# One transfer instead of two for eight of an expert stage's 96 weight loads

## The chip, the cores and the metric

The kernel runs on one core of a Trainium2 chip. The metric is device time in microseconds (us). An execution consists of the profiled span, from the first to the last instruction, and a little time around it.

## The reference

A transformer block with a mixture of experts is followed by a second block. Only the experts matter here: 512 tokens, width 1024, 16 experts, each of which takes the 64 tokens that rank it highest.

```python
a = silu(einsum("becd,edf->becf", xg, w_gate)) * einsum("becd,edf->becf", xg, w_up)
yo = einsum("becf,efd->becd", a, w_down) * gates[..., None]
```

Each expert has three matrices (`w_gate`, `w_up`, `w_down`) of 1024 x 1024 float32, 4 MB each, so the stage reads 48 matrices, 192 MB in units of 2^20 bytes. Every weight is used for one matrix product with 64 tokens.

## The kernel before

**Pairs and units.** The 16 experts are worked on in 8 pairs, numbered p = 0 to 7. Each matrix is cut into two half matrices of 512 rows (q = 0, 1). A half matrix is 2 MB, 16 KB in each of 128 partitions. A pair has 12 of them, 96 in all. They are numbered g = 0 to 95 in the order of use: for each pair the four of gate, the four of up and the four of down, and in each four the first halves of both experts, then the second halves. A half matrix in turn has two parts, a = 0 and 1, of 1 MB each (8 KB in each partition).

**Slots.** There are ten places in the on-chip memory, and g goes to slot g modulo 10. Slots 0 to 3 are the tiles `raw`, `ew_f`, `ew_a`, `ew_e`, slots 4 and 5 are `ew_c`, 6 and 7 are `ew_b`, 8 and 9 are `ew_d` and `ew_g`. So g = 0 to 9 are loaded ahead of the stage, and from g = 10 on a load has to wait until its slot has been read. These later loads are called refills here.

**Steps on PE.** `expert_step(p, w, q, ...)` at L1088 is one of four steps q of one of the three products w (0 gate, 1 up, 2 down) of a pair. It reads one part of two half matrices, one of each expert, in 16 instructions, and at its end gives the signal ("mu", p, w, q). Before it starts it waits for the landing of the part that it reads. Step 0 and 1 read parts 0 and 1 of the first two units, steps 2 and 3 those of the next two. Around the steps PE turns the hidden activations (L1115), scatters the pair before into the residual (L1128) and gathers the tokens of the next pair (L1063).

**Loads on SP.** All weight loads are issued by SP in one written order, on one hardware queue. `expert_load(g, a, b)` at L3074 loads parts a to b - 1 of unit g. A refill first waits for the last step that reads what it overwrites:

```python
if g >= ESLOTS:
    o = g - ESLOTS
    done(sp, ("mu", o // EUNITS, o % EUNITS // 4, 2 * (o % 4 // 2) + b - 1))
sp.dma_start(dst, src).then_inc(ew_in[LANDED[(g, a)][0]], 16)
```

Most refills are whole (a = 0, b = 2). The eight units in `HALVES` are loaded in two transfers each, and two neighbours are interleaved: part 0 of g, part 0 of g + 1, part 1 of g, part 1 of g + 1.

```python
for g in range(ESLOTS, EPAIRS * EUNITS):
    if g not in HALVES:
        expert_load(g, 0, 2)
    elif HALVES.index(g) % 2 == 0:
        for a in range(2):
            for e in range(2):
                expert_load(g + e, a, a + 1)
```

`cuts(g)` tells which transfers a unit consists of, and the table `LANDED` gives the semaphore and the count that mean that a part is there. Two parts of a unit in one transfer share one semaphore and land together.

Near the end of the stage two more loads run: the 1 MB matrix `keys` of the next stage, issued on ScalarE's queue (L1868) as soon as ("mu", 7, 1, 3) is given, and at the same signal SP's next load, a 1 MB part of `w_in_2`, behind the last experts.

Of the kernel before, what the change touches and what calls it, by code (L numbers as in the profile page):

```python
# [86 lines left out]
SCRATCH = 32  # L87


HALVES = (10, 11, 12, 13, 92, 93, 94, 95)  # L90


def cuts(g):

    return [(0, 1), (1, 2)] if g in HALVES else [(0, 2)]

# [57 lines left out]
def build(nc, t, out):  # L154
    with ExitStack() as ctx:
# [2838 lines left out]
        def _(sp):  # L2994
# [79 lines left out]
            def expert_load(g, a, b):  # L3074

                p, w, q, e = g // EUNITS, g % EUNITS // 4, g % 4 // 2, g % 2
                dst = expert_slot(g, a, b).rearrange("p q n -> p (q n)")
                src = experts[w][2 * p + e, q][:, a * 8 * UC:b * 8 * UC]
# [4 lines that stand above are left out]
# [13 lines left out]
# [5 lines that stand above are left out]
# [110 lines left out]
```

How the kernel before makes its waits and increments, by code:

```python
        @block.tensor  # L597
# [5 lines left out]
            def tile(free):  # L603
                b = n_tile[0] % NB
                n_tile[0] += 1
                if pending[b] is not None:
                    pe.wait_ge(*pending[b])
                pending[b] = free
                marks.tile = bank[b]
                return bank[b]
# [1 line left out]
            def flush():  # L613
                for b in range(NB):
                    if pending[b] is not None:
                        pe.wait_ge(*pending[b])
                        pending[b] = None
# [7 lines left out]
            def unit(u, kt=8):  # L625
                pe.wait_ge(w_lo_ready, u + 1)
                return [dense(w_slot(u, h), kt) for h in (True, False)]
# [1 line left out]
            def dense_tiles(u, name, m0, n, rhs, free, kt=8, ready=None, first=0, count=2):  # L630
                w = unit(u, kt)
                for i in range(first, count):
                    o = tile(free(m0 + i))
                    for k in range(kt):
                        if ready is not None and i == 0 and m0 == 0:
                            pe.wait_ge(ready[0], ready[1] + k + 1)
                        ins = mm3(o[:, 0:n], [x[:, k, i * P:(i + 1) * P] for x in w],
                                  [x[:, k, 0:n] for x in rhs], k == 0, k == kt - 1)
                    mark(ins, (name, m0 + i))
                marks.at[("unit", u)] = marks.at[(name, m0 + count - 1)]
# [12 lines left out]
            H = [H_hi, H_lo]
            pe.wait_ge(ones_set, 1)
            pe.wait_ge(consts_in, 16 * N_CONST)
```

## Time and profile before

| | us |
|---|---|
| median of 3 runs | 1891.04 |
| lowest and highest of them | 1889.45, 1892.95 |
| profiled execution, time | 1891.11 |
| its span | 1889.3 |
| TensorE (PE) busy | 1846.1 (98%) |
| VectorE (DVE) busy | 977.5 (52%) |
| ScalarE (ACT) busy | 624.3 (33%) |
| mean granted clock of TensorE, of full speed | 0.994 |

The expert stage runs from about 746 us to 1187 us of the span. A high busy share of PE is a mean over the whole kernel, and it does not say which resource sets the end of one stage. In this stage PE's matrix products stand beside loads of 427 GB/s.

### The profile page before, as it was taken

To read this page: it belongs to the slowest core of one execution; us is meant where nothing else is said; L and a number is where in the kernel's file an instruction comes from. 1 tells how busy PE (TensorE), PEld (TensorE's weight loads), DVE (VectorE), ACT (ScalarE), POOL (GpSimd) and SP (SyncE) were. 2 spreads that over 40 slices of the span, in tenths; PEclk is the share of its full clock that TensorE was granted. 3 is DMA by queue.
4 is the path that set the end of the run, shared out by engine and by line. 5 is a ranking of instruction groups with operands and counts; after the bars stand their busy time and mean duration, and the time that the engine had idled before them with its cause. 6 is when DMAs were issued, how large, how long until landed. Compare 5 with 4: busy or idle time off the path is not lost.

```text
span 1889.3 us, 22908 instructions
## 1 busy us (share of the span) xinstructions
PE 1846.1 (98%) x9724; PEld 1347.4 (71%) x9724; DVE 977.5 (52%) x1416; ACT 624.3 (33%) x909; POOL 0.2 (0%) x4
## 2 busy tenths in 40 slices
PE   7999999999999999999999999999999999999998
PEld 5788766688898786343443433797888779988898
DVE  6644255543554533222222322757755789777675
ACT  5322344433244421211112111444442345343331
POOL 0000000000000000000000000000000000000000
PEclk9999999999999999999999999999998999999999
DMA  6233211032244517999999999323321223333331
GB/s 186 90 92 108 68 51 37 23 93 89 90 134 135 199 45 301 427 427 427 429 427 427 428 427 411 109 75 88 89 68 45 81 76 108 103 103 101 101 112 45
DMA packets 136006, 324.82 MB, mean 172 GB/s; under 512 B 7505, under 2 KB 118369, under 8 KB 122465
## 3 DMA queue, kind: packets, MB, share of 16 engines
q1 hardware_dynamic: 135760, 322.32, 46.0%
q8 instruction: 77, 1.26, 0.3%
q10 hardware_dynamic: 144, 1.05, 0.1%
q14 instruction: 25, 0.20, 0.0%
HBM read 321.25 MB, written 2.10 MB: 171 GB/s over the span
## 4 chain that ended last, share of the span: by engine, by line
PE 84%; DMA 6%; DVE 5%; ACT 3%; issue 1%; SPq 0%; DVEq 0%; ACTq 0%
PE bank L621 18%; PE bank L623 18%; PE bank L622 18%; PE bank L1104 14%; DMA ew_g<-in_w_exp_up 2%; DMA ew_b<-in_w_exp_up 2%; DMA ew_f<-in_w_exp_up 2%; PE bank L1128 2%; PE bank L815 2%; PE bank L791 1%; PE bank L1063 1%; DVE w_lo L2130 1%; PE bank L1304 1%; ACT w_hi L1586 1%; PE bank L795 1%
## 5 line engine op out<-in xcount | busy, mean ns | idle before, releaser
L621 PE MATMUL bank<-H_hi,w_hi 128*128 128x512 f32 (+2 forms) x992 | 375.5, 379 | 4.7 <-DVE H_lo L2130 3.0
L622 PE MATMUL bank<-H_lo,w_hi 128*128 128x512 f32 (+2 forms) x992 | 369.9, 373 | 0.0
L623 PE MATMUL bank<-H_hi,w_lo 128*128 128x512 f32 (+2 forms) x992 | 369.9, 373 | 0.0
L2130 DVE TENSOR_TENSOR w_lo<-raw,w_hi 128x2048 fp32r<-128x2048 f32 (+2 forms) x110 | 209.7, 1919 | 222.1 <-ACT w_hi L1586 210.1
L621 PEld LDWEIGHTS bank<-H_hi,w_hi 128*128 128x128 f32 x992 | 186.2, 188 | 55.5 <-issue 14.9
L623 PEld LDWEIGHTS bank<-H_hi,w_lo 128*128 128x128 f32 x992 | 186.2, 188 | 36.3
L622 PEld LDWEIGHTS bank<-H_lo,w_hi 128*128 128x128 f32 x992 | 186.3, 188 | 35.1 <-issue 1.0
L1586 ACT ACTIVATE w_hi<-raw 128x2048 fp32r<-128x2048 f32 x74 | 141.1, 1907 | 129.7 <-PE bank L623 121.9
L2511 DVE SCALAR_TENSOR_TENSOR SG<-bank,gs,SG 128x512 f32<-128x512 f32 x16 | 11.3, 746 | 207.8 <-PE bank L1104 207.8
L621 PE MATMUL bank<-C_hi,w_hi 128*128 128x512 f32 x160 | 65.4, 409 | 3.7 <-DVE C_lo L2183 3.7
L622 PE MATMUL bank<-C_lo,w_hi 128*128 128x512 f32 x160 | 63.9, 399 | 0.0
L623 PE MATMUL bank<-C_hi,w_lo 128*128 128x512 f32 x160 | 63.9, 399 | 0.0
L1871 ACT ACTIVATE AT<-bank 128x512 f32<-128x512 f32 x16 | 9.6, 597 | 147.9 <-PE bank L1115 147.8
L2060 ACT ACTIVATE p<-bank 128x256 f32<-128x256 f32 x42 | 16.2, 385 | 124.8 <-PE bank L623 124.8
L2130 DVE TENSOR_TENSOR chunk_lo<-TK,chunk_hi 128x512 fp32r<-128x512 f32 x56 | 35.6, 687 | 41.8 <-ACT chunk_hi L1835 41.5
L1104 PE MATMUL bank<-ew_b,XG 128*64 128x512 f32 x224 | 49.4, 593 | 4.7 <-DMA ew_b<-in_w_exp_up 4.7
L1104 PE MATMUL bank<-ew_c,XG 128*64 128x512 f32 x224 | 49.4, 593 | 1.6 <-DMA ew_c<-in_w_exp_up 1.6
L621 PE MATMUL bank<-FF_hi,w_hi 128*128 128x512 f32 x128 | 50.6, 395 | 0.0
L622 PE MATMUL bank<-FF_lo,w_hi 128*128 128x512 f32 x128 | 50.6, 395 | 0.0
L623 PE MATMUL bank<-FF_hi,w_lo 128*128 128x512 f32 x128 | 50.6, 395 | 0.0
L1104 PE MATMUL bank<-ew_d,XG 128*64 128x512 f32 x96 | 44.0, 612 | 2.7 <-DMA ew_g<-in_w_exp_up 2.7
L1104 PE MATMUL bank<-raw,XG 128*64 128x512 f32 x96 | 43.8, 611 | 2.7 <-DMA ew_f<-in_w_exp_up 2.7
(555 smaller groups left out, 3777.6 us busy)
## 6 DMA issues: line engine op xcount, KB each, us to landing
raw<-in_w_in SPq DMA_DIRECT2D x36, 1024.0 KB, 5.6
raw<-in_w_ff SPq DMA_DIRECT2D x32, 1024.0 KB, 5.7
ew_b<-in_w_exp_up SPq DMA_DIRECT2D x8, 2048.0 KB, 27.3
ew_c<-in_w_exp_gate SPq DMA_DIRECT2D x8, 2048.0 KB, 27.6
ew_c<-in_w_exp_up SPq DMA_DIRECT2D x6, 2048.0 KB, 29.4
ew_b<-in_w_exp_gate SPq DMA_DIRECT2D x6, 2048.0 KB, 23.4
raw<-in_w_mem_kv SPq DMA_DIRECT2D x8, 1024.0 KB, 5.7
ew_d<-in_w_exp_up SPq DMA_DIRECT2D x4, 2048.0 KB, 26.9
```

Of the source, the lines that this page charges most:

```text
L621: pe.matmul(o, lhs[0], rhs[0], start=first, stop=False, **kw)
L622: pe.matmul(o, lhs[0], rhs[1], start=False, stop=False, **kw)
L623: return pe.matmul(o, lhs[1], rhs[0], start=False, stop=last, **kw)
L791: pe.matmul(o[h][:, :], qn[:, h, c], kn[:, h, :], start=True, stop=False)
L795: mark(pe.matmul(o[h][:, :], qr[r, c], kr[r, :], start=False, stop=True), ("sc", t, h, i))
L815: ins = pe.matmul(bank[7][:, c:c + P], vt[:, h, j, :], pt[:, h, j, :], start=(j == 0), stop=(j == TT - 1))
L1063: ins = pe.matmul(bank[4 + half][:, :], OH[:, tt, :], part[c % 3][:, :], start=(tt == 0 and part is chunk_hi), stop=(tt == TT - 1 and part ...
L1104: ins = pe.matmul(acc[half][r, :], lhs[:, k, r], views[e][:, j, half * S:(half + 1) * S], start=(k == 0), stop=(k == KT - 1))
L1128: ins = pe.matmul(o[:, :], part[:, m * P:(m + 1) * P], OT[:, p % 2, :], start=(part is YO_hi), stop=(part is YO_lo))
L1304: ins = pe.matmul(o[:, i * P:(i + 1) * P], a[r, hp, o0 + cp * P:o0 + (cp + 1) * P], b[r, hp, cp * P:(cp + 1) * P], start=True, stop=True)
L1586: act.activation(w_slot(u, True), raw[:, u % RAW, :], ACT.Copy).then_inc(w_hi_ready, 1)
L2130: return dve.tensor_tensor(out=dst, in0=src, in1=hi_part.bitcast(F32), op=ALU.subtract)
```

## The change

The tuple `HALVES` becomes empty. `cuts` then gives one transfer for each unit, and the loop over the refills takes its first branch each time. So units 10 to 13 and 92 to 95 are loaded whole, in order, and each waits for the later of the two steps that its two parts waited for. Whoever reads part 0 of such a unit waits for the whole.

```diff
-HALVES = (10, 11, 12, 13, 92, 93, 94, 95)
+HALVES = ()
```

## Rows read from the trace of the kernel before

**Rows 1.** Windows of 12 us over the stage, whole core.

```profile
core 0: us, PE busy (x) PEld busy (x) DVE busy (x) ACT busy (x) POOL busy (x), PEclk, DMA share, GB/s
762.00:774.00 12.00, 12.00 (x60) 3.98 (x58) 0.00 (x0) 2.55 (x3) 0.00 (x0) 1.00 1.02 430
...
1158.00:1170.00 12.00, 12.00 (x49) 5.39 (x50) 3.38 (x6) 0.60 (x1) 0.00 (x0) 0.87 1.01 421
```

**Rows 2.** Chain that ended last, over the stage: start us, us, what.

```profile
788.60 3.58 PE bank L1104 x16
...
1061.60 37.43 DMA ew_g<-in_w_exp_up
...
1122.28 35.48 DMA ew_f<-in_w_exp_up
...
1157.90 8.61 PE bank L1104 x32
...
1171.66 13.88 PE bank L1104 x64
```

**Rows 3.** SP's queue in order of time, first refills: start us, us, what.

```profile
750.20 0.33 SPq L3082 DMA_DIRECT2D raw<-in_w_exp_down  x1
...
753.63 0.33 SPq L3082 DMA_DIRECT2D raw<-in_w_exp_down  x1
754.00 0.43 SPq L3082 DMA_DIRECT2D ew_f<-in_w_exp_down  x1
...
762.50 0.44 SPq L3082 DMA_DIRECT2D ew_e<-in_w_exp_gate  x1
...
787.41 0.43 SPq L3082 DMA_DIRECT2D ew_g<-in_w_exp_up  x1
...
798.71 0.33 SPq L3082 DMA_DIRECT2D raw<-in_w_exp_down  x1
```

**Rows 4.** DMA issues at 692.69, 750.20, 754.00, 762.50, 787.41: KB, us to landing.

```profile
raw<-in_w_exp_gate SPq DMA_DIRECT2D x1, 2048.0 KB, 8.2
...
raw<-in_w_exp_down SPq DMA_DIRECT2D x1, 1024.0 KB, 5.0
...
ew_f<-in_w_exp_down SPq DMA_DIRECT2D x1, 1024.0 KB, 9.6
...
ew_e<-in_w_exp_gate SPq DMA_DIRECT2D x1, 1024.0 KB, 11.1
...
ew_g<-in_w_exp_up SPq DMA_DIRECT2D x1, 2048.0 KB, 15.7
```

**Rows 5.** Window of 1 us before the first refill's data, columns as in rows 1.

```profile
750.00:751.00 1.00, 1.00 (x8) 0.42 (x6) 0.00 (x0) 0.00 (x0) 0.00 (x0) 1.00 0.04 16
```

**Rows 6.** Last loads: SP's last issue, its landing, the landing of keys.

```profile
1145.58 4.25 SPq L3082 DMA_DIRECT2D ew_c<-in_w_exp_down  x1
...
ew_c<-in_w_exp_down SPq DMA_DIRECT2D x1, 1024.0 KB, 34.6
...
raw<-in_keys ACTq DMA_DIRECT2D x1, 1024.0 KB, 10.5
```

**Rows 7.** PE in order of time: start us, us, what, [idle before it <-releaser].

```profile
1030.39 7.09 PE L1104 MATMUL bank<-ew_c,XG 128*64 128x512 f32 x32 [1.63 <-DMA ew_c<-in_w_exp_up]
1040.18 2.37 PE L1104 MATMUL bank<-ew_b,XG 128*64 128x512 f32 x10 [2.70 <-DMA ew_b<-in_w_exp_up]
...
1157.90 1.09 PE L1104 MATMUL bank<-raw,XG 128*64 128x512 f32 x1 [2.71 <-DMA ew_f<-in_w_exp_up]
...
1178.51 7.04 PE L1104 MATMUL bank<-ew_c,AT 128*64 128x512 f32 x32
```

**Rows 8.** Windows of 1 us after two of PE's waits, columns as in rows 1.

```profile
1040.00:1041.00 1.00, 0.82 (x4) 0.40 (x6) 0.00 (x0) 0.00 (x0) 0.00 (x0) 1.00 1.00 426
...
1158.00:1159.00 1.00, 1.00 (x4) 0.41 (x6) 0.00 (x0) 0.00 (x0) 0.00 (x0) 0.50 0.96 401
```

## The prediction, made before the changed kernel ran

> **What bounds the kernel now.** I read the windows over the expert stage first, then the chain of waits, then SP's queue with the landing of each load, and at last PE's own timeline where it waits for loads.
>
> The windows show that from 762 us to 1170 us, in 34 windows of 12 us of which the first and the last stand here, the DMA engines are busy all the time, at 421 to 430 GB/s [rows 1]. PE is busy too in most of these windows, so the busy shares alone do not say who sets the end. The chain does. In the later pairs it steps from PE to a load and back. The last load of up lands at 1061.60 + 37.43 = 1099.03 us in pair 6 and at 1122.28 + 35.48 = 1157.76 us in pair 7 [rows 2]. Between the two lie 12 loads of 2 MB, so one load takes 58.73 / 12 = 4.89 us, and that is the pace of the stage. The 35 us and 37 us are time in a full queue, since such a load needs 4.9 us itself. PE stands still in front of the loads: 1.63 us at 1030 us, 2.70 us at 1040 us, 2.71 us at 1157 us [rows 7]. In the first pairs it doesn't. There PE is ahead on the ten units that were loaded early and spends that lead pair by pair.
>
> So the stage ends at a time that is made of two things: when the unbroken stream of refills starts, and how much PE work is left after the last load that PE has to wait for. Both are what the change touches.
>
> **The start of the stream.** The first refill goes out at 750.20 us, when step 0 of gate in pair 0 is done; the next parts of the same two units go out at 753.63 us, when step 1 is done [rows 3]. Whole transfers must wait for step 1, so the first one goes out at 753.63 us. That is 3.43 us later. Nothing else is in the queue then: between 750 and 751 us the engines move 16 GB/s [rows 5]. SP stands at this wait with every later refill behind it. PE does not notice at once, since units 10 and 11 are first read by step 2 of down at 788.60 us [rows 2].
>
> The delay of the stream is a little less than 3.43 us. Before, the last of the first eight 1 MB parts is issued at 762.50 us and lands 11.1 us later, at 773.6 us [rows 3, 4]. After, a first transfer of 2 MB lands 8.2 us after its issue when it is alone, as the one at 692.69 us did [rows 4], so at 753.63 + 8.2 = 761.8 us, and three more at 4.89 us end at 776.5 us. The same 8 MB are there 2.9 us later. So the bounds are 2.9 and 3.4 us. I take 3.1, nearer to the value from landings, since a lone first transfer is the case that the row shows.
>
> Is this delay kept? It would be given back if the queue ran dry further on, at a moment that PE's pace fixes. The tightest place I find is the refill at 798.71 us: the load ahead of it, issued at 787.41 us, lands 15.7 us later, at 803.1 us [rows 3, 4]. So 4.4 us of work are still ahead when it is issued, and a lone transfer needs only 8.2 - 4.9 = 3.3 us beyond its own data, part of which lies behind the last byte. The queue does not run dry, and with the stream 3 us later it is fuller still. Then PE falls behind the loads earlier in pair 5, by waiting 3.1 us in all, and from there everything follows the loads, 3.1 us late.
>
> **The end of the stream.** After the load that lands at 1157.76 us come the four units of down, and keys, 1 MB, joins them from ScalarE's queue. PE needs 8.61 us for the two steps that this load releases, then scatters and turns, and does the four steps of down from 1171.66 us in one piece of 13.88 us [rows 2], steps 2 and 3 from 1178.51 us on [rows 7]. The last 1 MB part, issued at 1145.58 us, lands 34.6 us later, at 1180.18 us [rows 6]. Before, only step 3 reads it, and that begins at about 1178.51 + 7.04 / 2 = 1182.0 us, so it is in time. After, step 2 reads units 94 and 95, and waits for all of unit 95. Units 92 and 93, at two loads behind 1157.76 us, are there at 1167.5 us, in time for 1171.66 us, so step 0 costs nothing.
>
> Unit 95 ends the same bytes, so it lands at 1180.18 us on the old scale. PE goes on 0.14 us after a landing (1157.76 to 1157.90 us). The wait is 1180.18 + 0.14 - 1178.51 = 1.8 us. If whole transfers keep the pace of 4.89 us, the four units take 19.6 us and keys half of a load, 2.4 us, so unit 95 lands at 1179.8 us and the wait is 1.4 us. If the engines served keys only after the units, it would land at 1177.3 us and PE would not wait: the lower end is 0. I take 1.6 us, since keys lands 10.5 us after its issue [rows 6], ahead of the last units, which shows that it is served beside them. Steps 2 and 3 then follow without cover, and the scatter and the next stage behind them.
>
> **What costs nothing.** SP issues eight transfers fewer, at 0.33 to 0.44 us each [rows 3], in places where it waits for PE's next step anyway. The same bytes go to the same places. The queue ahead of the changed transfers in the middle of the stage is untouched.
>
> **Sum.** 1891.11 us of the profiled execution (span 1889.3; the median of the runs is 1891.04) + 3.1 + 1.6 = 1895.8 us. With the bounds 2.9 and 1.4, or 3.4 and 1.8, it is 1895.4 to 1896.3 us.
>
> **The rivals.**
>
> First: PE's clock falls in the new wait at the end. After the wait of 2.71 us at 1157 us the granted clock was 0.50 of full speed, the lower level of 1.2 GHz, and two steps took 8.61 us [rows 2, 8]. After the wait of 2.70 us at 1040 us it stayed at 1.00, and after the one of 1.63 us two steps took 7.09 us [rows 7, 8]. A wait of 1.6 us is like the last. But if the clock this time does not fall at the load of 1157.76 us, PE comes to the end 1.5 us early and waits 3.1 us, and a fall is likelier. Price: 8.61 - 7.09 = 1.5 us, so 1897.3 us.
>
> Second: the wait at the end is hidden, because keys gives way to larger transfers. Against it speaks that keys was served beside the halves. The sum is then 1891.11 + 3.1 = 1894.2 us.
>
> Third, not slower by what counts: the stream's late start is absorbed. Place: a dry queue between 762 and 1030 us, decided by whether a later refill finds less than about 3 us of work ahead of it. The windows without a gap speak against it. Then only the end costs: 1892.7 us.
>
> Fourth, faster: each transfer costs time of its own in the stream, whatever its size. A lone 1 MB took 5.0 us and a lone 2 MB 8.2 us [rows 4], so the part that does not grow with size is 2 x 5.0 - 8.2 = 1.8 us, and eight transfers fewer would save 14.4 us: 1895.8 - 14.4 = 1881.4 us. Against it: in a full queue the parts landed at 754.00 + 9.6 = 763.6 us and, four later, at 773.6 us [rows 3, 4]. That is 2.5 us for each 1 MB, against 4.89 / 2 = 2.45 us in a whole transfer, so the fixed part overlaps. The page "DMA: Bandwidth & Descriptors" of the Trainium skill, section "Anatomy of one DMA", gives this rule as a fixed cost of about 2.0 us plus bytes / 436e3 in us, for transfers that GpSimd issues. By it, eight transfers fewer would be an estimated 16 us; these rows agree with it for lone transfers and not for queued ones.
>
> **How the numbers follow.** Forecast 0.54, clock 0.22, end hidden 0.12, start absorbed 0.08, cost per transfer 0.04. The likeliest gives 1895.8 us. The range 1893.7 to 1897.6 us holds the first three and leaves out the last two and some of the edges. A difference under 0.2%, 3.8 us, can't be told from no change here. The forecast lies at 4.7 us, close above it, so I give a tenth of its chance to "within"; with the second and third rivals that makes 0.26. Slower is 0.70, faster 0.04.
>
> **What the profile would show.** SP's first refill at the end of step 1, and no issue at the end of step 0; unit 13 landing some 3 us later; three waits of PE in pair 5 where there were two; the last load of up about 3 us later; a wait of PE between steps 1 and 2 of the last down, which there was not before, and the clock after it. The prediction fails if the stream catches up, if the last unit lands before PE is there, or if PE runs at half its clock after it.

## The result

The changed kernel took 1897.1 us (median of 12 executions, 1893.32 to 1902.23), the kernel before 1891.03 us (median of 12, 1884.56 to 1892.95). The ratio is 1.0038, with a 95% interval from 1.0027 to 1.0049: slower by 7.2 us (5.1 to 9.3), so 1898.2 us on the scale of the runs before. The direction is the one forecast. The size is larger than the forecast 4.7 us, and by the ratio the time lies above the range. The median of these 12 executions, 1897.1 us, lies within it.

The profiled execution took 1896.78 us with a span of 1895.0 us, 5.7 us more than before.

**The first refills.** SP's queue, start us and us, answers to [rows 3]:

```profile
753.47 0.33 SPq L3082 DMA_DIRECT2D raw<-in_w_exp_down  x1
753.85 0.55 SPq L3082 DMA_DIRECT2D ew_f<-in_w_exp_down  x1
761.97 0.33 SPq L3082 DMA_DIRECT2D ew_a<-in_w_exp_gate  x1
762.34 0.43 SPq L3082 DMA_DIRECT2D ew_e<-in_w_exp_gate  x1
```

The landings of the first and the last of these four (KB, us from issue to landing) answer to [rows 4]:

```profile
raw<-in_w_exp_down SPq DMA_DIRECT2D x1, 2048.0 KB, 8.1
...
ew_e<-in_w_exp_gate SPq DMA_DIRECT2D x1, 2048.0 KB, 13.9
```

No load is issued at 750 us any more. Unit 13 is there at 762.34 + 13.9 = 776.2 us, which is 22.8 us after the end of step 1 (753.47 us, the issue that it releases). Before, the same 8 MB were there 773.6 - 753.63 = 20.0 us after it. The stream is 2.8 us late.

**The stream afterwards.** Windows of the whole core, one between step 0 and step 1 and two over the stage, answer to [rows 1, 5]; the last two columns are the DMA engines' busy share and GB/s:

```profile
750.00:751.00 1.00, 1.00 (x6) 0.29 (x4) 0.00 (x0) 0.00 (x0) 0.00 (x0) 1.00 0.00 0
762.00:774.00 12.00, 12.00 (x58) 4.00 (x56) 0.00 (x0) 2.55 (x3) 0.00 (x0) 1.00 1.01 429
1158.00:1170.00 12.00, 9.53 (x37) 3.71 (x38) 0.87 (x2) 0.00 (x0) 0.00 (x0) 0.86 1.01 429
```

The gap ahead of the first refill is empty, and after it the rate is as before. Nothing is given back on the way: the last load of up lands 0.14 us before PE goes on at 1160.47 us (the last line but one of the next view), so 406.86 us after the end of step 1, and 1157.76 - 753.63 = 404.13 us before. That is 2.73 us later.

**PE's waits for loads**, in order of time, with the idle time in brackets, answer to [rows 7]:

```profile
982.99 7.09 PE L1104 MATMUL bank<-ew_c,XG 128*64 128x512 f32 x32 [1.40 <-DMA ew_c<-in_w_exp_up]
...
1033.14 8.78 PE L1104 MATMUL bank<-ew_c,XG 128*64 128x512 f32 x32 [2.71 <-DMA ew_c<-in_w_exp_up]
1042.93 7.09 PE L1104 MATMUL bank<-ew_b,XG 128*64 128x512 f32 x32 [1.01 <-DMA ew_b<-in_w_exp_up]
...
1160.47 1.08 PE L1104 MATMUL bank<-raw,XG 128*64 128x512 f32 x1 [2.71 <-DMA ew_f<-in_w_exp_up]
...
1182.59 7.09 PE L1104 MATMUL bank<-ew_c,AT 128*64 128x512 f32 x32 [1.39 <-DMA ew_c<-in_w_exp_down]
```

The first line is a wait that was not there before: PE meets the loads one pair earlier. The last line is the other new one, 1.39 us in front of step 2 of the last down. After it the two steps take 7.09 us, so the clock did not fall there.

**The end.** The chain of waits over the last steps answers to [rows 2], the landing of keys to [rows 6]:

```profile
1144.19 38.26 DMA ew_c<-in_w_exp_down
1182.45 0.14 issue
1182.59 7.09 PE bank L1104 x32
1189.67 1.31 PE bank L997 x10
```

```profile
raw<-in_keys ACTq DMA_DIRECT2D x1, 1024.0 KB, 13.4
```

The chain now comes from unit 95, where before it ran through four steps of PE in one piece. The steps end at 1189.67 us, 436.20 us after the end of step 1 of gate in pair 0. Before, it was 1171.66 + 13.88 = 1185.55 us, 431.92 us after it. This length I call the stage. It has grown by 4.28 us: about 2.8 us of late start and 1.4 us of wait.

**Where the rest of the profiled 5.7 us lies.** From the end of the stage up to 1228.81 us (changed kernel) the two traces run 4.11 us apart, product by product. Then they part. The windows of 3 us at the same place of the two programs show it (columns as in rows 1, the third from the end is the granted clock). Before:

```profile
1229.00:1232.00 3.00, 3.00 (x28) 3.00 (x27) 2.90 (x5) 1.45 (x3) 0.00 (x0) 1.00 0.03 5
```

After:

```profile
1232.00:1235.00 3.00, 3.00 (x16) 3.00 (x16) 2.97 (x6) 1.46 (x2) 0.00 (x0) 0.50 0.00 0
```

PE is busy all the time in both, but with 16 products instead of 28: its clock stood at 0.50 of full speed. No load is waited for there. From then on the traces are 5.65 us apart (a transfer that waits for PE, `pmix`, is issued at 1255.63 us before and at 1261.28 us after). So one fall of the clock, far behind the change, makes 1.5 us of the 5.7 us.

### The profile page after: what moved, and what is told of

It is laid out like the page before. It is cut to its first block, busy times and chain, and to the rows that moved or that the text cites. A ratio compares the mean times of both kernels' runs of the same rounds, so it can differ in the third digit from the quotient of the medians.

```text
span 1895.0 us, 22900 instructions
## 1 busy us (share of the span) xinstructions
PE 1849.5 (98%) x9724; PEld 1350.3 (71%) x9724; DVE 977.6 (52%) x1416; ACT 624.3 (33%) x909; POOL 0.2 (0%) x4
## 4 chain that ended last, share of the span: by engine, by line
PE 82%; DMA 8%; DVE 5%; ACT 3%; issue 1%; SPq 0%; DVEq 0%; ACTq 0%
PE bank L621 18%; PE bank L623 18%; PE bank L622 18%; PE bank L1104 12%; DMA ew_b<-in_w_exp_up 2%; DMA ew_c<-in_w_exp_down 2%; DMA ew_g<-in_w_exp_up 2%; DMA ew_c<-in_w_exp_up 2%; PE bank L815 2%; PE bank L791 1%; PE bank L1128 1%; PE bank L1063 1%; DVE w_lo L2130 1%; PE bank L1304 1%; ACT w_hi L1586 1%
```

## The experiments

Two theories were to be told apart. A: the loads explain all that the change itself does, the late start and the wait at the end add up, and the rest is how often TensorE's clock fell in the runs that were compared. Rivals: the whole loss is in the start or in the end (B in the expectations puts it all in the start), or what is left over belongs to the change, by its later start (D) or by its end (C).

The time of an execution varies by more than 11 us between runs of one kernel. So the stage is measured in each trace, from the issue on SP that the end of step 1 of gate in pair 0 releases, to the end of the last step of down. The total is given beside it.

| kernel | from, us | to, us | stage, us | against before | ratio of totals (95%) |
|---|---|---|---|---|---|
| before | 753.63 | 1185.55 | 431.92 | | |
| changed | 753.47 | 1189.67 | 436.20 | +4.28 | 1.0038 (1.0027 to 1.0049) |
| e1, last four whole | 757.10 | 1190.44 | 433.34 | +1.42 | 1.0005 (0.9993 to 1.0018) |
| e2, first four whole | 756.34 | 1191.03 | 434.69 | +2.77 | 1.0012 (1.0001 to 1.0023) |
| e3, delay behind the stage | 753.86 | 1185.56 | 431.70 | -0.22 | 1.0006 (0.9991 to 1.0022) |
| e4, 90 and 91 in parts too | 753.22 | 1183.66 | 430.44 | -1.48 | 1.0002 (0.9986 to 1.0019) |
| e5, 54 units in parts | 755.94 | 1189.63 | 433.69 | +1.77 | 1.0022 (1.0007 to 1.0036) |
| e6, four units in parts | 754.02 | 1185.70 | 431.68 | -0.24 | 1.0018 (0.9997 to 1.0040) |
| e7, changed once more | 754.40 | 1190.91 | 436.51 | +4.59 | 1.0037 (1.0022 to 1.0051) |
| e8, changed, keys behind | 753.84 | 1188.66 | 434.82 | +2.90 | 1.0018 (1.0004 to 1.0033) |
| e9, e4 with keys behind | 753.82 | 1182.24 | 428.42 | -3.50 | 0.9995 (0.9980 to 1.0011) |

Before and e3, with the same loads and a fall of the clock at the same place, differ by 0.22 us, and the two traces of the changed kernel by 0.31 us, so the measure holds to about 0.3 us where the falls are alike. It does hold falls of the clock too: where the chain at the end runs through PE's own work, a fall at the last load of up makes the stage 1.5 us longer, as e6 shows below. Of the eight traces in which PE waits 2.70 to 2.72 us for that load, seven show the fall there, and e6 does not.

### The two halves of the change

```diff
-HALVES = (10, 11, 12, 13, 92, 93, 94, 95)
+HALVES = (10, 11, 12, 13)
```

> Only the last four loads become whole (92 to 95); the first four refills stay in two parts each. Theory A (start and end add up): the stream starts as in the kernel before, and PE waits some 1.4 to 1.6 us between steps 1 and 2 of the last down; the stage ends about 1.5 us later and the time is +1.5 us (1892.5). Theory B (the end is hidden, all of the loss comes from the start): +0. Theory C (the loss beyond 4.2 us that the changed kernel shows, 1.9 to 3 us, hangs on the wait at the end): +3.5 to +4.5.

```diff
-HALVES = (10, 11, 12, 13, 92, 93, 94, 95)
+HALVES = (92, 93, 94, 95)
```

> Only the first four refills become whole (10 to 13); the last four loads stay in two parts each. Theory A: the stream starts 2.7 us later, the stage ends 2.5 to 2.7 us later, no wait inside the last down; time +2.6 us (1893.6). Theory B: as the changed kernel, +6. Theory C: +2.6; a theory D (the loss beyond 4.2 us hangs on the later start): +4.5 to +5.5.

With the last four whole, the chain of waits ends like that of the changed kernel, and the stage grows by 1.42 us:

```profile
1183.22 0.14 issue
1183.35 7.09 PE bank L1104 x32
1190.44 1.31 PE bank L997 x10
```

With the first four whole, the last four steps are again one piece without a wait, and the stage grows by 2.77 us:

```profile
1177.14 13.88 PE bank L1104 x64
1191.03 1.31 PE bank L997 x10
```

1.42 + 2.77 = 4.19 us, against 4.28 us for both. Start and end add up, and the rival with the whole loss at the start has fallen. The fit further below puts the totals of e1 at +2.2 us and of e2 at +2.5 us at equal clock (within 0.7), so neither bears the loss that C or D gives it.

### Fewer units in parts

```diff
-HALVES = (10, 11, 12, 13, 92, 93, 94, 95)
+HALVES = (10, 11, 94, 95)
```

> The kernel before with only units 10, 11, 94 and 95 in two parts; 12, 13, 92 and 93 become whole. Theory A (only the first refill's issue and the last landing count; units 12 and 13 find a full queue, 92 and 93 land before PE is there): the stage, from the end of step 1 of gate in pair 0 to its end, stays at 431.9 us within 0.3 us. Rival (each whole transfer has its share in the 4.3 us): about 434 us.

The stage is 431.68 us, as forecast, but not for the reason given: two differences cancel. Units 12 and 13 are now issued when step 3 is done, the first at 762.51 us, where before a part of unit 12 went out at 758.69 us, and the queue does not hold enough until then. The engines move 217 GB/s here, against 430 GB/s before [rows 1]:

```profile
762.00:764.00 2.00, 2.00 (x12) 0.59 (x10) 0.00 (x0) 1.42 (x2) 0.00 (x0) 1.00 0.92 217
```

The last load of up then lands at 1159.43 us, 405.41 us after step 1, and 404.13 us before: the stream is 1.28 us late. But the clock did not fall after the wait for it, and the two steps took 7.09 us instead of 8.61 us [rows 2]:

```profile
1122.27 37.16 DMA ew_f<-in_w_exp_up
...
1159.56 7.09 PE bank L1104 x32
```

So whole units 12 and 13 do have a price behind two units in parts, 1.3 us of the stream, which 1.5 us of clock hides here. Only for 92 and 93 does the trace bear the theory out: the four steps of the last down wait for nothing. In the changed kernel 12 and 13 cost nothing more, since two whole units ahead of them keep the queue full until 761.97 us, when the first of them is issued.

### A delay without any change of the loads

```diff
-            idle(bank[0], 5)
+            idle(bank[0], 21)
```

> The kernel before, its loads as they are, with 16 more dummy products of the identity (some 0.26 us each, about 4.2 us) on PE behind the last step of the experts, which computes nothing that is used. All that follows starts 4.2 us later at an unchanged state of the loads. Theory A (what the changed kernel loses beyond 4.2 us is the granted clock of TensorE in later stages, which falls at some places in some executions, and the size of a shift decides nothing): +4.2 us on the mean of the runs, with a spread of several us. Theory D (a stage that starts later meets the clock's falls at other places and loses more by it): +6 to +7. If the mean is +4.2 and the changed kernel's mean stays at +7, the rest belongs to the loads.

The dummy products took 4.89 us instead of 1.31 us, so all that follows is 3.58 us later; the stage itself kept its length. The mean of 12 executions rose by 1.5 us over the 35 of before that ran beside them (1893.18 against 1891.68 us), less than the delay that the trace shows. The means of the granted clock agree with that: 0.9942 against 0.9930. The raw totals can't resolve 3.6 us, and theory D's loss beyond the delay does not show.

### The changed kernel once more, at equal clock

> The changed kernel once more, to tell how far its distance from the kernel before depends on the runs that are compared. Theory A (4.3 us from the loads, the rest from how often TensorE's clock fell in the runs that were compared): at equal mean granted clock +4.2 to +4.3 us; the raw difference may lie between 2.5 and 7.5 us. Theory D (the rest belongs to the change): +6 to +7.5 at equal clock too.

The ratio is 1.0037, after 1.0038 in the first comparison. Each execution comes with its mean granted clock over the span, and time goes with it: of the 70 executions of before in these comparisons, the 15 with a clock of 0.996 or 0.997 took 1884.7 to 1887.1 us, and those with 0.993 took about 1891 us. A fit by least squares over 178 executions (70 of before, 24 of the changed kernel, 12 each of e1 to e5, e8 and e9), with one offset for each kernel and one slope for the clock, gives 1.56 us for 0.001 of clock. At equal clock the changed kernel is then 4.8 us slower (within 0.6), and e3 3.4 us (within 0.7), where its trace shows 3.58 us. So D's 6 us and more are outside, and the value lies a little above A's. The last number shows that the fit finds a delay of known size. It does not do so everywhere: put into the same fit with the nine executions of before beside it, e6 is 3.1 us slower (within 0.9), of which its trace explains the 1.3 us of the stream. The rest is open. The fit also treats all falls alike, and they are not: after the one at 1033 us the changed kernel waits 1.01 us for its next load, and e7, where the clock stayed up there, waits 2.70 us, so this fall cost nothing.

The profiled execution of this run shows how large a part of the clock lies in single places. The window holds the same part of the second block in both, which begins 1.3 us later in e7. Changed kernel, first profile:

```profile
1452.00:1464.00 12.00, 12.00 (x52) 10.58 (x52) 1.50 (x2) 1.19 (x2) 0.00 (x0) 0.57 0.00 0
```

Changed kernel, e7:

```profile
1452.00:1464.00 12.00, 12.00 (x88) 10.95 (x89) 3.82 (x8) 2.01 (x7) 0.00 (x0) 1.00 0.05 16
```

The same kernel stands at half clock here for some 10 us in one execution and not at all in the other. From one group of 16 products of L1364 to the next it is 1465.08 - 1448.94 = 16.14 us in the first and 1461.72 - 1450.25 = 11.47 us in e7, so the fall costs 4.7 us. The execution without it took 1893.42 us.

### Many more transfers of the same bytes

```diff
-HALVES = (10, 11, 12, 13, 92, 93, 94, 95)
+HALVES = tuple(g for g in range(10, 96) if g % 10 < 6)
```

> The kernel before with every refill that goes to one of the first six slots in two parts: 54 units instead of 8, so 46 more transfers of the same bytes. Theory A (in a full queue a transfer has no time of its own, only some 0.05 us for each part): the stage, from the end of step 1 of gate in pair 0 to its end, grows by at most 46 x 0.1 = 4.6 us less the 1.5 us that parts of units 90 and 91 give, so 0 to +3 us. Rival (each transfer costs about 1.8 us of the stream, as lone ones do): 46 x 1.8 = +80 us.

The stage is 1.77 us longer than before. Against e4, which has 90 and 91 in parts too, it is 433.69 - 430.44 = 3.25 us for 44 transfers more, 0.07 us each on the mean. The rival with a price per transfer, 1.8 us each, has fallen by a factor of 25.

### What makes the wait at the end

```diff
-act.dma_start(raw[:, u % RAW, :], keys_in[:, :]).then_inc(raw_in[u % RAW], 16)
 ...
+done(sp, ("mu", EPAIRS - 1, 1, 3))
+sp.dma_start(raw[:, U0["zk"] % RAW, :], keys_in[:, :]).then_inc(raw_in[U0["zk"] % RAW], 16)
 matrix("zlr", z, 1, zcol["zlr"])
```

> The changed kernel with the 1 MB of keys issued by SP behind unit 95 instead of by ScalarE beside the last units. Theory A (the wait of 1.4 us between steps 1 and 2 of the last down comes from keys taking part of the engines): unit 95 lands about 2.4 us earlier, the wait is gone, the stage ends 1.4 us earlier than in the changed kernel, +2.8 us against the kernel before. Rival (two whole loads behind each other are too late anyway): the wait stays at 1.4 us.

The wait is gone, and the four steps of the last down end at 1188.66 us without a break (chain of waits, its last part):

```profile
1175.78 12.88 PE bank L1104 x60
1188.66 1.31 PE bank L997 x10
```

The stage is 434.82 us, 1.38 us shorter than with keys beside the last units, which is the whole of the new wait. What stays, 2.90 us, is the late start.

### Two versions that were to beat both

```diff
-HALVES = (10, 11, 12, 13, 92, 93, 94, 95)
+HALVES = (10, 11, 12, 13, 90, 91, 92, 93, 94, 95)
```

> The kernel before with units 90 and 91, the last two of up, in two parts each as well. Theory A (after the last load PE must have as little work left as possible): step 2 of the last up runs while the second parts are still coming, PE reaches the last down about 4 us earlier, and the stage ends with the last part of unit 95, at 1180.2 us, plus 0.14 and one step of 3.5 us, at 1183.9 instead of 1185.5 us: -1.7 us (1889.4). Rival (PE's own work from the last up to the end is the chain, and the loads of down are never waited for): -4 us.

The stage ends 1.48 us earlier than before. The chain of waits now ends with the last landing and one step:

```profile
1179.87 0.14 issue
1180.00 3.65 PE bank L1104 x16
1183.66 1.31 PE bank L997 x10
```

But the last part lands where it did before, 426.65 us after step 1 (1179.87 - 753.22), and 1180.18 - 753.63 = 426.55 us before. What is gone is PE's wait of 2.7 us for the last load of up and the fall of the clock behind it. Without that fall PE would have been done 1.5 us earlier in the kernel before too, an estimate from 8.61 and 7.09 us. So the gain in the stage may be the fall alone, and the totals agree with that: the ratio is 1.0002, and at equal clock -0.2 us (within 0.7).

> The kernel before with units 90 and 91 in two parts as well and keys behind unit 95. Theory A: the waits of 1.2 and 1.4 us in the last down, which came with parts of 90 and 91, are gone, and the stage ends some 2 to 2.5 us earlier than with those parts alone, 3.5 to 4 us earlier than in the kernel before; but keys lands only at about 1180 us, and ScalarE splits it (1.9 us) before it can take the last result, which may give back up to 2 us. So -1.5 to -4 us. Rival (the whole 2.5 us is given back by ScalarE's order): -1.5 us or less.

The edit is e4's and e8's together. The stage ends 3.50 us earlier than before (the fall at the last load of up is missing here too, as in e4), but the work behind it waits for keys on ScalarE, in the order written there. ScalarE in order of time, with its idle time and what ended it:

```profile
1180.97 1.91 ACT L1586 ACTIVATE w_hi<-raw 128x2048 fp32r<-128x2048 f32 x1 [10.92 <-DMA raw<-in_keys]
1182.79 1.25 ACT L1882 ACTIVATE YO_hi<-bank,gs 128x512 fp32r<-128x512 f32 x2
```

PE's first scatter then starts at 1185.92 us, after 2.36 us of idle time. A later landmark, the 16 products of L1205, comes 0.9 us earlier than before in relation to step 1 of pair 0 (1206.14 - 753.82 = 452.32 us against 1206.85 - 753.63 = 453.22 us). So 2.6 of the 3.5 us are given back. The total can't be told from before (ratio 0.9995; at equal clock -0.7 us, within 0.7).

## Why the prediction was right and wrong

**Right in the mechanism.** The stream of loads sets the end of the stage, its first issue moved from step 0 to step 1, and the delay was kept to the end: unit 13 was 2.8 us late, keys, which goes out at the end of up, 2.5 us late by the clock of the span (1169.06 against 1166.55 us), and 0.16 us more in relation to step 1. PE waited between steps 1 and 2 of the last down. Steps 0 and 1 of it waited for nothing. The clock did not fall after the new wait in any of the three profiles that have it (the changed kernel, e1, e7), so the first rival did not come true there.

**The two terms were a little too large.** The start was taken as 3.1 us and measured 2.77 us (e2). Its lower bound, 2.9 us, was made from landings, with 8.2 us for the first and 4.89 us for each of the three behind it, and that was the better end: the first landed after 8.1 us and the three behind it 4.89 us apart (776.24 - 761.57 = 14.67 us). The wait was taken as 1.6 us and measured 1.39 us in the trace and 1.42 us by e1, the lower of its two bounds. The reason that was weighed, that keys gives way, is true in part: keys lands 13.4 us after its issue beside whole transfers, and 10.5 us beside parts [rows 6]. The other traces agree: 12.9 us beside whole transfers (e1, e7), 10.6 to 11.0 us beside parts (e2 to e6). So a smaller part of its bytes was served ahead of unit 95. The page "DMA: Bandwidth & Descriptors" of the Trainium skill, section "Queues, rings and completion order", says that each DMA engine takes turns between the queues that have work for it, a packet at a time. That keys got less beside rows of 16 KB than beside rows of 8 KB agrees with it; how many rows such a packet holds, no run here shows.

**What failed is the sum.** The step is "1891.11 us of the profiled execution (span 1889.3; the median of the runs is 1891.04) + 3.1 + 1.6 = 1895.8 us". It took the falls of the clock in one execution as those of every run, and put what differs between runs at nothing. The range had a fall in it only at the place of the new wait, as the first rival. The clock falls elsewhere too, in stages that the change does not touch, and one such place is worth 1.5 us, another 4.7 us. In the first comparison, the 12 runs of the kernel before have a mean of 1889.9 us, 1.2 us under the mean of the 70 later ones (1891.15 us), and three of them took 1884.6 to 1885.6 us; their clocks are not on record. The 12 of the changed kernel have a mean clock of 0.9923 against 0.9933 in those 70, at 1.56 us for 0.001 some 1.5 us. With the 4.3 us of the stage that makes 7.0 us of the 7.3 us between the two means. Over all runs on record, 24 of the changed kernel and 82 of the one before, the means are 5.8 us apart, which would have been inside the range. So the loads gave 4.3 us against the forecast 4.7 us, and the excess is put down to the clock of the runs compared. That part rests on means and a fit; no trace of those executions shows it.

**The clock inside the stage.** The 4.28 us compare two executions that both have the fall at the last load of up. In the kernel before it lies on the path to the end, and without it PE would be done at about 1184.0 us; the last part and one step behind it (3.65 us in e4) allow 1180.18 + 0.14 + 3.65 = 1183.97 us. In the changed kernel the end hangs on unit 95, so a clock that stays up would give nothing there, and between two such executions the stage would lose an estimated 5.8 us. The first rival saw the longer wait that this makes, but gave it a price only through a second fall.

**Three details.** The extra wait of PE was forecast in pair 5; it came in pair 4, at 983 us: a stream 2.8 us later made PE wait 1.40 us there, so PE's lead was down to 1.4 us by then. And the rivals that would have given time back, a dry queue and a cost per transfer, are both refuted here, by the windows after and by e5; in e6 the queue did run dry. The rule quoted from the page "DMA: Bandwidth & Descriptors" of the Trainium skill, section "Anatomy of one DMA", agrees with the rows of lone transfers only in its fixed part, 1.8 us against about 2.0 us: by it 2 MB would take an estimated 6.8 us, and they took 8.2 us [rows 4].

**What stays open.** Whether the change makes falls of the clock likelier in the second block. The mean clocks of the changed kernel (24 runs, 0.9928) and of the one before (70 runs, 0.9933) are too near for their spread to tell. The executions with a clock of 0.996 or more are not spread evenly: 15 of 70 before, 1 of 24 of the changed kernel, none of 24 of e1 and e2. A later start alone does not do it, since e3, which starts the second block 3.6 us later, has 5 of 12.

## What to carry to other kernels

When a stage lives from a stream of loads, the first issue and the last landing have a price: cut the loads small there (a 1 MB part that went out a step earlier was worth 2.8 us, a last part that landed before its reader 1.4 us). The middle can stay whole as long as the queue never runs dry: where the loads behind the first small ones were issued a step later, it did, for 1.3 us (e6). An unchanged length alone does not show that nothing changed: look at the last landing and at the clock beside it. Ask what shares the queue with the last load; moving 1 MB behind it removed a wait of 1.4 us, but whoever reads that megabyte may then set the end. And where the granted clock varies between executions, give the sum a term for it, or compare a stage inside the traces instead of totals.

## What the runs showed of the hardware that was not expected

- TensorE's clock fell to its lower level, 1.2 GHz, without any wait. At 1448 us of the kernel before PE was at half clock for 10 us while products kept it busy throughout, those of 64 rows and 64 columns among them; in e6, e7 and e9 the same stretch ran at full clock, and was 4.7 us shorter. The fall near 1231 us of the changed kernel came behind products that use 16 rows (L1254, L1257). Each short fall on PE's own path cost 1.5 to 1.7 us; the one at 1033 us, ahead of a wait for a load, cost nothing.
- A transfer more in a full queue cost 0.07 us (e5 against e4), where a lone one has an estimated 1.8 us that do not grow with its size (5.0 us for 1 MB, 8.2 us for 2 MB).
- The share of the engines that a second queue gets depends on the transfers it meets: 1 MB landed after 10.5 to 11.0 us beside 1 MB transfers and after 12.9 to 13.4 us beside 2 MB transfers.
